# A first key block begun in the opening, a first convolution piece in the projection, and tables prepared later

## The chip, the cores and the metric

The kernel runs on one Trainium2 chip, on all eight of its cores at once; every core computes 64 of the 512 tokens of one encoder layer and shares nothing with the others while it runs. Each core has a tensor engine (PE; its weight loads are listed as PEld), a vector engine (DVE, VectorE), a scalar engine (ACT, ScalarE), a general engine (POOL, GpSimd), a queue engine that issues DMAs (SP), and 16 DMA engines. The metric is the device time of the slowest core, in microseconds (us). TensorE's granted clock is listed as a share of its full clock: 1.0 is 2.4 GHz, 0.5 is 1.2 GHz.

## What is computed

One layer: layer norm, a combined projection, windowed attention beside a Hyena operator (two gated long convolutions whose filters come from a small network), a group norm, the output projection, and a layer of single-neuron experts that are picked by product keys. The part around the change, cut:

```python
h = layer_norm(x, ln0_g, ln0_b)
proj = h @ w_in[l]                       # q, k, v, and three Hyena parts: v, x1, x2
attn = windowed_gqa(q, k, v, rel_bias, sink[l])
kf = implicit_filters_fft(S, ...)        # spectra of the filters
u = short_conv(hy, conv_w, conv_b)       # width 3, depthwise
v, x1, x2 = jnp.split(u, 3, axis=-1)
z = v
for o, gate in enumerate((x1, x2)):      # two long convolutions by FFT
    z = gate * fft_long_conv(z, kf[:, o], hy_bias[o])
mix = group_rms_norm(concat([attn, z]), mix_norm_g[l]) @ w_out[l]
h = layer_norm(alpha * h + mix, ...)
out = layer_norm(alpha * h + peer(h), ...)   # experts gathered by index
```

## The kernel before

The program has three stages, each a block of its own that all engines leave together through a barrier; behind it SP clears the semaphores of the stage that has ended before it issues anything of the next one.

**Opening** (to about 142 us): the filter network, the spectra of its filters, and the first layer norm, whose result stands transposed in `xs` (`h0T_split`), as a high part and a low remainder. It also loads and splits the first weights. Its last work on TensorE are 12 filler products (`keep_clock`, L271); its last DMA is the store of the last spectrum.

**Projection** (142 to 435 us): 44 blocks of weights in the order of `block_order`: first kv 0, q 0, kv 1, q 1, kv 2, q 2, kv 3, q 3 (block 0 to block 7), then sixteen hy blocks with own blocks (q, x2, out) between them. A wide block (kv with 320 columns, hy with 512) is 16 row groups of three matmuls (L922 to L924: high by high, high by low, low by high); an own block of q or out is 8 matmuls (L955, L956). Each block has two pieces of 512 KB. A piece goes through four hands: SP loads it into one of four buffers (L130), as soon as the piece four before it has been split; ScalarE writes the rounded high half (L140), for which the block three before must be done; VectorE writes the low half (L146); TensorE waits for both pieces of its block. Blocks 0 and 1 are split in the opening, and pieces 4 to 7 are loaded there. All engines walk through one list of tasks (`projection_tasks`); after a hy block there are a short convolution on ScalarE and VectorE (`conv`), and two tasks later its transposition to tokens on TensorE (`to_tokens`, L1017) and a copy by ScalarE (L1218) into `v_tok` or `x1_tok`.

VectorE prepares the tables of the short convolution (`prepare`, L1047 to L1059), for which seven small DMAs must have landed. Here this stands right behind the split of block 2, ahead of all other work of the stage, and ScalarE waits for it (`tables_ready`) before it takes up its first task. SP issues those seven DMAs first, and then the pieces from 8 on.

**Convolutions, mixing and experts** (435 us to the end): `LongConvs` works through steps of pieces and back transforms. A piece is 16 matmuls (L1301) of the table `dft` and `v_tok` into two banks of PSUM; ScalarE copies the even part (L1320), VectorE adds, subtracts and multiplies with a spectrum (L1326 to L1344). `dft` (1 MB) is loaded at the end of the projection, behind the last weights (L900). Later the experts' rows are gathered by index, from 578 us to the end.

## Time and profile before

| | us |
|---|---|
| runs shown | 992.35, 997.31 (median), 1037.66 |
| profiled execution, its time | 991.53 |
| its span, slowest core (core 2) | 990.0 |
| spans of the eight cores | 979.1 to 990.0 |
| TensorE, VectorE, ScalarE, GpSimd busy in the span | 554.1, 671.5, 262.1, 233.4 |
| HBM traffic | 240 GB/s over the span |

One run of the three, 1037.66, had a disturbed die and is compared with nothing. Times in the rows below are counted from the start of the core's span. A row by time reads: start, duration, engine, line, operation, what it writes and from what, how often; in brackets how long the engine had been idle before, and what ended the wait.

### The profile page before, as it was taken

How to read it: one execution, taken by the hardware profiler on the slowest of the kernel's cores; microseconds unless marked ns; L12 is line 12 of the kernel's file. 1: busy time of each engine (PE TensorE's matmuls, PEld its weight loads, DVE VectorE, ACT ScalarE, POOL GpSimd, SP SyncE). 2: the span in 40 equal slices, each digit the busy share in tenths (PEclk: the TensorE clock that was granted, in tenths of full speed). 3: DMA queues.
4: the chain of work that ended last, by engine and by line, in shares of the span. 5: the costliest groups of instructions: out<-in, count | busy, mean ns of one | idle time of the engine just before them, and what ended most of it. 6: DMA issues, size and time to landing. Idle time of an engine off the chain costs nothing.

```text
span 990.0 us, 9843 instructions; the slowest of 8 cores (979.1 to 990.0 us)
## 1 busy us (share of the span) xinstructions
PE 554.1 (56%) x2860; PEld 438.3 (44%) x2860; DVE 671.5 (68%) x964; ACT 262.1 (26%) x490; POOL 233.4 (24%) x180
## 2 busy tenths in 40 slices
PE   5888878899999999999996991000000000000004
PEld 3576667788877877778882660000000000000001
DVE  4788854555455355739875345997789778977866
ACT  1577632443444245521010031110011001100000
POOL 2356540000000000007752011341114111416510
PEclk9999989999999999999997995555555555555557
DMA  8646345844443535649639969999999999999995
GB/s 210 156 140 172 132 144 146 254 142 151 153 132 124 170 127 170 170 150 320 211 129 303 331 199 319 344 340 346 342 347 343 346 345 343 336 349 348 337 345 171
DMA packets 40969, 238.55 MB, mean 241 GB/s; under 512 B 5449, under 2 KB 10889, under 8 KB 28628
## 3 DMA queue, kind: packets, MB, share of 16 engines
q0 software_dynamic: 9968, 134.22, 39.4%
q1 hardware_dynamic: 30948, 103.70, 34.1%
q8 instruction: 24, 0.39, 0.2%
q14 instruction: 29, 0.24, 0.1%
HBM read 227.95 MB, written 9.96 MB: 240 GB/s over the span
## 4 chain that ended last, share of the span: by engine, by line
DMA 32%; PE 9%; DVE 8%; issue 5%; ACT 1%; DVEq 0%; POOL 0%; POOLq 0%; ACTq 0%
DMA expert_pair_work<-peer_uv,picks 19%; DMA expert_pair_work<-peer_uv,last_pick_rows 4%; DMA expert_pair_x<-peer_uv,picks 3%; DMA expert_pair_v<-peer_uv,picks 3%; DVE expert_sums L1973 3%; DMA expert_pair_w_out<-peer_uv,picks 3%; PE mixing_acc L1301 2%; PE mixing_acc L1312 2%; PE mixing_acc L1494 1%; PE mixing_acc L1667 1%; DVE products L1340 1%; DVE imaginary_part L1338 1%; DVE mixing_acc L1326 1%; DVE mixing_acc L1327 1%; DVE mixing_acc L1339 1%
## 5 line engine op out<-in xcount | busy, mean ns | idle before, releaser
L271 PE MATMUL mixing_acc<-ones_sb 128*128 128x128 f32 x62 | 9.2, 301 | 322.2 <-DVE expert_sums L1973 322.2
L271 PEld LDWEIGHTS mixing_acc<-ones_sb 128*128 128x128 f32 x62 | 8.2, 209 | 323.7 <-issue 323.7
L922 PE MATMUL in_acc<-h0T_split,in_w_split 128*128 128x512 f32 (+1 forms) x320 | 120.7, 377 | 8.8 <-DVE in_w_split L146 5.9
L146 DVE TENSOR_TENSOR in_w_split<-raw_weights,in_w_split 128x1024 fp32r<-128x1024 f32 x86 | 101.7, 1221 | 34.2 <-ACT in_w_split L140 33.8
L923 PE MATMUL in_acc<-h0T_split,in_w_split 128*128 128x512 f32 (+1 forms) x320 | 120.3, 376 | 0.0
L924 PE MATMUL in_acc<-h0T_split,in_w_split 128*128 128x512 f32 (+1 forms) x320 | 120.2, 376 | 0.0
L140 ACT ACTIVATE in_w_split<-raw_weights 128x1024 fp32r<-128x1024 f32 x88 | 89.0, 1052 | 27.9 <-DMA raw_weights<-w_in 25.4
L1359 POOL TENSOR_TENSOR products<-products,imaginary_part 128x512 f32<-128x512 f32 x15 | 19.1, 1274 | 323.3 <-DVE products L1340 323.3
L1923 DVE SCALAR_TENSOR_TENSOR expert_pair_work<-expert_pair_work,h 128x2048 f32<-128x2048 f32 x27 | 61.8, 2291 | 35.9 <-DMA expert_pair_work<-peer_uv,picks 35.9
L1947 ACT ACTIVATE expert_weights<-expert_dots 128x1 f32<-128x1 f32 x60 | 12.2, 203 | 272.1 <-DVE expert_pair_work L1923 126.5
L922 PEld LDWEIGHTS in_acc<-h0T_split,in_w_split 128*128 128x128 f32 x320 | 60.9, 190 | 21.1 <-issue 10.6
L547 PE MATMUL filter_spectrum_acc<-taps_sum_difference,filter_dft 128*128 128x256 f32 x256 | 62.7, 393 | 7.6 <-DVE spectrum_piece L647 7.6
L923 PEld LDWEIGHTS in_acc<-h0T_split,in_w_split 128*128 128x128 f32 x320 | 60.9, 190 | 10.1
L924 PEld LDWEIGHTS in_acc<-h0T_split,in_w_split 128*128 128x128 f32 x320 | 60.8, 190 | 10.0
L1973 DVE SCALAR_TENSOR_TENSOR expert_sums<-expert_pair_work,expert_weights,expert_sums 128x2048 f32<-128x2048 f32 x27 | 63.4, 2347 | 0.7 <-ACT expert_weights L1950 0.7
L1881 POOL DMA_INDIRECT expert_pair_work<-peer_uv,picks x27 | 35.1, 1300 | 120.8 <-DVE expert_sums L1973 119.6
L1071 DVE TENSOR_TENSOR edges<-edge_taps,in_acc 128x7 f32<-128x7 f32 x16 | 2.6, 163 | 87.2 <-ACT conv L1168 87.2
L1301 PE MATMUL mixing_acc<-v_tok,dft 128*128 128x256 f32 x256 | 56.1, 379 | 1.1 <-PEq L795 1.1
L547 PEld LDWEIGHTS filter_spectrum_acc<-taps_sum_difference,filter_dft 128*128 128x128 f32 x256 | 48.3, 195 | 17.6 <-issue 11.3
L1301 PEld LDWEIGHTS mixing_acc<-v_tok,dft 128*128 128x128 f32 x256 | 48.6, 190 | 7.9 <-issue 1.3
L1923 DVE SCALAR_TENSOR_TENSOR expert_pair_w_out<-expert_pair_w_out,h 128x2048 f32<-128x2048 f32 x16 | 36.6, 2289 | 17.5 <-DMA expert_pair_w_out<-peer_uv,picks 17.5
L1168 ACT ACTIVATE conv<-in_acc,tap_bias,taps 128x512 f32<-128x512 f32 x16 | 12.4, 778 | 101.5 <-PE in_acc L924 101.5
(311 smaller groups left out, 1239.5 us busy)
## 6 DMA issues: line engine op xcount, KB each, us to landing
raw_weights<-w_in SPq DMA_DIRECT2D x88, 512.0 KB, 5.5
spectra<-spectrum_piece SPq DMA_DIRECT2D x16, 512.0 KB, 3.3
filter_spectrum<-spectra SPq DMA_DIRECT2D x16, 512.0 KB, 5.2
h<-x SPq DMA_DIRECT2D x4, 1024.0 KB, 12.5
w_out_rows<-w_out SPq DMA_DIRECT2D x4, 1024.0 KB, 8.2
wq_in_Y<-peer_wq SPq DMA_DIRECT2D x4, 1024.0 KB, 11.7
wq_in_w_out<-peer_wq SPq DMA_DIRECT2D x4, 1024.0 KB, 17.1
w_pairs<-f_w SPq DMA_DIRECT2D x8, 256.0 KB, 7.8
```

Source lines behind the costliest of these rows:

```text
L140: act.activation(self.part(i, 0), self.raw[:, i % RAW, :], ACT.Copy).then_inc(self.hi_ready, 1)
L146: engine.tensor_tensor(self.part(i, 1), self.raw[:, i % RAW, :], self.part(i, 0).bitcast(F32), ALU.subtract).then_inc(self.lo_ready[i % 2], 1)
L547: mm = pe.matmul(piece_ps[:, i % 2, par, part * UNIT:(part + 1) * UNIT], dft[:, 2 * par + x, at:at + P], sums[:, u % 2, part, 2 * par + x, :],
L922: pe.matmul(out, hi, xs[:, 0, k, 0:cols], start=k == 0, stop=False)
L923: pe.matmul(out, hi, xs[:, 1, k, 0:cols], start=False, stop=False)
L924: mm = pe.matmul(out, lo, xs[:, 0, k, 0:cols], start=False, stop=k == KC - 1)
L1301: mm = pe.matmul(out[:, q, :], self.dft[:, 2 * par + x, part * 2 * P + j * P:part * 2 * P + (j + 1) * P], self.z_tok[:, 2 * par + x, self. ...
L1312: mm = pe.matmul(out[:, b, :], self.idft[:, f, b * P:(b + 1) * P], self.Y[:, c, f % 2, f // 2, b // 2, :], start=f == 0, stop=f == 3)
L1359: engine.tensor_tensor(im, im, self.im_part[:, m % 4, :, :], ALU.add).then_inc(self.im_ready, 1)
L1881: pool.indirect_dma_start(self.place(n).rearrange("p x c -> p (x c)"), None, a["peer_uv"], bass.IndirectOffsetOnAxis(self.routing.picks[:, ...
L1923: return dve.scalar_tensor_tensor(row, row, 1.0, self.h1[:, :], ALU.mult, ALU.mult, accum_out=self.dots[:, n:n + 1]).then_inc(self.dotted, 1)
L1973: dve.scalar_tensor_tensor(sums, self.place(n)[:, 1, :], self.weights[:, n:n + 1], sums, ALU.mult, ALU.add).then_inc(self.summed, 1)
```

## The change

1. **First key block.** The three-matmul loop becomes a function, `wide_products`. At the end of the opening TensorE no longer runs the 12 fillers; it waits for the weights of block 0 and the low parts of the norm, and runs row groups 0 to 8 of block 0 (27 matmuls) into PSUM bank 0. In the projection block 0 runs row groups 9 to 15. For this the eight PSUM banks are one tensor, `banks`, of the whole program instead of one by stage.
2. **First convolution piece.** The 16 matmuls of piece 0 are cut in two halves (`transform_half`) that TensorE runs at the end of the projection, into the banks that the convolutions then read. In the last stage TensorE only tells that piece 0 is there and begins with piece 1.
3. **Tables later.** `prepare` and ScalarE's wait for it move behind the task of block 4 (kv 2).
4. **Last transpositions.** The next to last `to_tokens` moves ahead of the last own block; the last one stands between the two halves of the piece.
5. ScalarE begins the last stage with a copy of one column into `routing.gates`.

```diff
+FIRST_ROWS = 9
+def wide_products(pe, w, xs, out, n, cols, rows):
+    for k in rows:
+        at = slice(k * P, (k + 1) * P)
+        hi, lo = w.block(n)[:, 0, at], w.block(n)[:, 1, at]
+        pe.matmul(out, hi, xs[:, 0, k, 0:cols], start=k == 0, stop=False)
+        pe.matmul(out, hi, xs[:, 1, k, 0:cols], start=False, stop=False)
+        mm = pe.matmul(out, lo, xs[:, 0, k, 0:cols], start=False, stop=k == KC - 1)
+    return mm
...
-            keep_clock(pe, taps_ps[:, 0, :], consts["ones"], 12)
+            w.wait_block(pe, 0)
+            pe.wait_ge(lo_ready, 4 * TT)
+            wide_products(pe, w, xs, taps_ps[:, 0, 0:WIN], 0, WIN, range(FIRST_ROWS))
...
+def transform_half(pe, out, dft, z_tok, c, j, par):
+    for part in range(2):
+        for x in range(2):
+            mm = pe.matmul(out[:, part, :], dft[:, 2 * par + x, part * 2 * P + j * P:part * 2 * P + (j + 1) * P],
+                           z_tok[:, 2 * par + x, c * UNIT:(c + 1) * UNIT], start=x == 0, stop=x == 1)
+    return mm
...
+    after[("kv", 2)] = [("tables", 0)]
+    last = len(block_order()) - 1
...
+        elif n == last - 1:
+            tasks.append(("to_tokens", 2 * HC - 2))
-    return tasks + [("to_tokens", 2 * HC - 2), ("to_tokens", 2 * HC - 1)]
+    return tasks + [("first_piece", 0), ("to_tokens", 2 * HC - 1), ("first_piece", 1)]
...
+                rows = range(FIRST_ROWS if n == 0 else 0, KC)
+                wide_products(pe, w, xs, acc[:, b % BANKS, 0:cols], n, cols, rows).then_inc(w.block_done, 1)
...
+                elif task == "first_piece":
+                    dft, dft_landed = conv_ahead[0], conv_ahead[2]
+                    if i == 0:
+                        pe.wait_ge(dft_landed, 16)
+                        pe.wait_ge(kept, 2)
+                    pe.wait_ge(done, 2 * HC - 1 + i)
+                    transform_half(pe, acc[:, i, :].rearrange("p (a c) -> p a c", a=2), dft, v_tok, 0, 0, i)
...
-            prepare()
             for task, i in TASKS:
...
+                elif task == "tables":
+                    prepare()
...
-            act.wait_ge(tables_ready, 1)
             for task, i in TASKS:
+                if task == "tables":
+                    act.wait_ge(tables_ready, 1)
...
+            pe.sem_inc(convs.u_ready, 1)
             for step, (kind, i) in enumerate(LongConvs.STEPS):
+                if step == 0:
+                    continue
...
+            act.activation(routing.gates[:, 0:1], consts["ones"][:, 0:1], ACT.Copy)
...
+        banks = whole.ps("banks", [P, 8, 512])
```

What stands in a row on TensorE where the opening ends and the projection begins, before (`taps_acc` and `in_acc` are banks of PSUM, `L322` and `L906` the way through the barrier):

```order
L547 MATMUL filter_spectrum_acc<-taps_sum_difference,filter_dft 128x256 x3
L271 MATMUL taps_acc<-ones_sb 128x128 x12
L322 UNCONDITIONAL_BRANCH
L906 UNCONDITIONAL_BRANCH [waits barrier_Pool_Activation_PE_DVE_SP_release]
L922 MATMUL in_acc<-h0T_split,in_w_split 128x320 [waits filters_w_in_lo_ready0,filters_w_in_lo_ready1]
L923 MATMUL in_acc<-h0T_split,in_w_split 128x320
L924 MATMUL in_acc<-h0T_split,in_w_split 128x320
```

and now (each bank is a part of `banks`; the three matmuls stand there nine times ahead of the barrier and seven times behind it):

```order
L557 MATMUL banks<-taps_sum_difference,filter_dft 128x256 x3
L323 MATMUL banks<-h0T_split,in_w_split 128x320 [waits filters_w_in_lo_ready0,filters_w_in_lo_ready1,norm0_lo_ready]
L324 MATMUL banks<-h0T_split,in_w_split 128x320
L325 MATMUL banks<-h0T_split,in_w_split 128x320
...
L334 UNCONDITIONAL_BRANCH
L927 UNCONDITIONAL_BRANCH [waits barrier_Pool_Activation_PE_DVE_SP_release]
L323 MATMUL banks<-h0T_split,in_w_split 128x320 [waits filters_w_in_lo_ready0,filters_w_in_lo_ready1]
```

The fillers are gone, and the first products of block 0 stand in their place.

On VectorE at the start of the projection, before:

```order
L1037 UNCONDITIONAL_BRANCH [waits barrier_Pool_Activation_PE_DVE_SP_release]
L146 TENSOR_TENSOR in_w_split<-raw_weights,in_w_split 128x1024 [waits filters_w_in_hi_ready] x2
L1047 TENSOR_SCALAR group_gain<-group_gain 128x16 [waits tables_landed,filters_bias_landed]
...
L1059 TENSOR_TENSOR attention_bias<-attention_bias,key_mask 128x1280
L146 TENSOR_TENSOR in_w_split<-raw_weights,in_w_split 128x1024 [waits edge_taps_ready,filters_w_in_hi_ready]
L146 TENSOR_TENSOR in_w_split<-raw_weights,in_w_split 128x1024 [waits filters_w_in_hi_ready] x15
```

and now:

```order
L1060 UNCONDITIONAL_BRANCH [waits barrier_Pool_Activation_PE_DVE_SP_release]
L147 TENSOR_TENSOR in_w_split<-raw_weights,in_w_split 128x1024 [waits filters_w_in_hi_ready] x12
L1071 TENSOR_SCALAR group_gain<-group_gain 128x16 [waits tables_landed,filters_bias_landed]
...
L1083 TENSOR_TENSOR attention_bias<-attention_bias,key_mask 128x1280
L147 TENSOR_TENSOR in_w_split<-raw_weights,in_w_split 128x1024 [waits edge_taps_ready,filters_w_in_hi_ready]
L147 TENSOR_TENSOR in_w_split<-raw_weights,in_w_split 128x1024 [waits filters_w_in_hi_ready] x5
```

Twelve splits, pieces 4 to 15, stand ahead of the tables now, where it was two; the split that waits for them (`edge_taps_ready`) is that of piece 16 instead of piece 6, on ScalarE as well.

On TensorE where the projection ends, before (`attn_split` are the own blocks, `conv` the transpositions to tokens, `v_tok,dft` the first piece):

```order
L955 MATMUL own_acc<-in_w_split,attn_split 128x512 [waits filters_w_in_lo_ready0,filters_w_in_lo_ready1]
...
L956 MATMUL own_acc<-in_w_split,attn_split 128x512
L1017 MATMUL conv_turned<-ident_sb,conv 128x128 [waits conv_done,conv_kept]
L1017 MATMUL conv_turned<-ident_sb,conv 128x128 x3
L1017 MATMUL conv_turned<-ident_sb,conv 128x128 [waits conv_done,conv_kept]
L1017 MATMUL conv_turned<-ident_sb,conv 128x128 x3
L795 UNCONDITIONAL_BRANCH
L2165 UNCONDITIONAL_BRANCH [waits barrier_Pool_Activation_PE_DVE_SP_release]
L1301 MATMUL mixing_acc<-v_tok,dft 128x256 [waits dft_landed]
L1301 MATMUL mixing_acc<-v_tok,dft 128x256 x31
```

and now:

```order
L1040 MATMUL banks<-ident_sb,conv 128x128 [waits conv_done,conv_kept]
L1040 MATMUL banks<-ident_sb,conv 128x128 x3
L970 MATMUL banks<-in_w_split,attn_split 128x512 [waits filters_w_in_lo_ready0,filters_w_in_lo_ready1]
...
L971 MATMUL banks<-in_w_split,attn_split 128x512
L767 MATMUL banks<-v_tok,dft 128x256 [waits dft_landed,conv_kept,conv_done]
L767 MATMUL banks<-v_tok,dft 128x256 x3
L1040 MATMUL banks<-ident_sb,conv 128x128 [waits conv_done,conv_kept]
L1040 MATMUL banks<-ident_sb,conv 128x128 x3
L767 MATMUL banks<-v_tok,dft 128x256 [waits conv_done]
L767 MATMUL banks<-v_tok,dft 128x256 x3
L820 UNCONDITIONAL_BRANCH
L2186 UNCONDITIONAL_BRANCH [waits barrier_Pool_Activation_PE_DVE_SP_release]
```

One transposition moved ahead of the last own block, and the wait for `dft` with eight rows of the first piece (each row of the order is two matmuls of the trace) moved ahead of the barrier.

## Rows read from the trace of the kernel before

**Rows 1.** By stage, core 2: length; busy PE, PEld, DVE, ACT, POOL; clock; DMA; GB/s

```profile
142.40:188.30 45.90, 39.17 (x225) 36.91 (x226) 19.22 (x22) 18.30 (x22) 1.75 (x2) 0.93 0.72 196
188.30:435.30 247.00, 241.94 (x1137) 194.54 (x1135) 130.26 (x226) 101.74 (x142) 0.00 (x0) 1.00 0.49 153
578.00:990.00 412.00, 31.61 (x192) 18.13 (x188) 320.57 (x339) 46.70 (x149) 105.53 (x71) 0.53 0.96 330
```

**Rows 2.** By time, core 2, around TensorE's longest wait

```profile
157.06 0.18 DVE L1047 TENSOR_SCALAR group_gain<-group_gain 128x16 f32<-128x16 f32 x1 [7.40 <-DMA group_gain<-mix_g]
158.02 1.48 DVE L1059 TENSOR_TENSOR attention_bias<-attention_bias,key_mask 128x1280 f32<-128x1280 f32 x1
159.93 0.44 ACT L1164 ACTIVATE kv<-in_acc 128x320 f32<-128x320 f32 x1 [11.58 <-DVE attention_bias L1059]
163.92 0.47 PE L955 MATMUL own_acc<-in_w_split,own_split 128*128 128x512 f32 x1 [3.79 <-DVE in_w_split L146]
```

**Rows 3.** By time, core 2: splits of weights and the first 512-column block

```profile
147.31 2.36 DVE L146 TENSOR_TENSOR in_w_split<-raw_weights,in_w_split 128x1024 fp32r<-128x1024 f32 x2 [7.83 <-ACT in_w_split L140]
166.35 1.06 ACT L140 ACTIVATE in_w_split<-raw_weights 128x1024 fp32r<-128x1024 f32 x1 [1.87 <-DMA raw_weights<-w_in]
171.22 1.06 ACT L140 ACTIVATE in_w_split<-raw_weights 128x1024 fp32r<-128x1024 f32 x1 [3.81 <-DMA raw_weights<-w_in]
184.61 1.06 ACT L140 ACTIVATE in_w_split<-raw_weights 128x1024 fp32r<-128x1024 f32 x1 [0.65 <-DMA raw_weights<-w_in]
188.29 0.39 PE L922 MATMUL in_acc<-h0T_split,in_w_split 128*128 128x512 f32 x1
```

**Rows 4.** By time, core 2: what SP issues

```profile
140.46 1.24 SPq L475 DMA_DIRECT2D spectra<-spectrum_piece  x1
149.99 0.36 SPq L130 DMA_DIRECT2D raw_weights<-w_in  x1
```

**Rows 5.** Weights of core 2: issue to landing, 118 to 200 us, then pieces 8 and 9

```profile
DMA to landing us min/median/max: 3.6/6.1/10.6
...
DMA to landing us min/median/max: 7.7/8.1/8.5
```

**Rows 6.** Busy time in the stretches of blocks 0 and 2, core 2

```profile
142.00:151.10 9.10, 8.66 (x49) 8.70 (x50) 2.36 (x2) 3.49 (x4) 2.02 (x2) 0.81 0.91 276
152.90:160.20 7.30, 7.23 (x49) 6.93 (x47) 2.33 (x7) 0.27 (x1) 0.00 (x0) 1.00 0.44 145
```

**Rows 7.** By time, core 2: TensorE's fillers at the end of the opening

```profile
136.69 2.84 PE L271 MATMUL taps_acc<-ones_sb 128*128 128x128 f32 x24
```

**Rows 8.** By time, core 2: the end of the projection

```profile
423.86 0.33 SPq L900 DMA_DIRECT2D dft<-dft  x1
432.17 0.40 PE L956 MATMUL own_acc<-in_w_split,attn_split 128*128 128x512 f32 x1
432.40 0.63 PE L1017 MATMUL conv_turned<-ident_sb,conv 128*128 128x128 f32 x4
434.71 0.60 ACT L1218 ACTIVATE x_tok<-conv_turned 128x512 f32<-128x512 f32 x1 [0.96 <-PE conv_turned L1017]
```

**Rows 9.** The chain that ended last, core 2: into the convolutions

```profile
435.76 3.71 PE mixing_acc L1301 x16
439.53 1.28 ACT L1320
441.53 0.70 DVE mixing_acc L1326
```

**Rows 10.** The table dft, core 2: issue to landing

```profile
DMA to landing us min/median/max: 6.4/6.4/6.4
```

**Rows 11.** By time, core 3: its first 512-column block

```profile
core 3 of [0, 1, 2, 3, 4, 5, 6, 7], span 988.2 us
183.68 0.39 PE L922 MATMUL in_acc<-h0T_split,in_w_split 128*128 128x512 f32 x1
```

**Rows 12.** Pieces 8 and 9 of core 3: issue time and landing

```profile
L130 SPq DMA_DIRECT2D raw_weights<-w_in x2: 363/366/368, 150.4 to 150.9; - x2
DMA to landing us min/median/max: 5.6/6.0/6.4
```

More of the change, by code:

```diff
@@ L314, in opening_tasks, with opening_stage @@
     return tasks + [("combine", 2 * UNITS - 1)]
[L317 removed]
+def wide_products(pe, w, xs, out, n, cols, rows):
[6 more added lines that the diff above has]
+    return mm
+def opening_stage(nc, early_at, prelude_at, w_at, a, xs, y_norm, consts, hidden, hidden_parts, bias, bias_landed, rcol, g_stored, w, banks):
     with Scope(nc, early_at) as early, Scope(nc, prelude_at) as pre, Scope(nc, w_at) as s:
@@ L832, in projection_stage @@
         ident_r = s.sb("ident_rounded", [P, P], F32R)
-        acc = s.ps("in_acc", [P, BANKS, 512])
-        own_acc = s.ps("own_acc", [P, 512])
-        S_ps = s.ps("scores", [P, 512])
-        T_ps = s.ps("turned_probs", [P, 512])
-        O_ps = s.ps("attn_out", [P, 512])
-        conv_ps = s.ps("conv_turned", [P, 512])
+        acc = banks[:, 0:BANKS, :]
+        own_acc, S_ps, T_ps, O_ps, conv_ps = (banks[:, BANKS + i, :] for i in range(5))
         attn_ready = s.sem("attn_split_ready")
@@ L917, in wide_block @@
                 cols = T if kind == "hy" else WIN
-                out = acc[:, b % BANKS, 0:cols]
-                for k in range(KC):
-                    rows = slice(k * P, (k + 1) * P)
-                    hi, lo = w.block(n)[:, 0, rows], w.block(n)[:, 1, rows]
-                    pe.matmul(out, hi, xs[:, 0, k, 0:cols], start=k == 0, stop=False)
-                    pe.matmul(out, hi, xs[:, 1, k, 0:cols], start=False, stop=False)
-                    mm = pe.matmul(out, lo, xs[:, 0, k, 0:cols], start=False, stop=k == KC - 1)
-                mm.then_inc(w.block_done, 1)
+                rows = range(FIRST_ROWS if n == 0 else 0, KC)
+                wide_products(pe, w, xs, acc[:, b % BANKS, 0:cols], n, cols, rows).then_inc(w.block_done, 1)
             def own_rows(q):
@@ L1039, in _ @@
             links = Chain(dve, chain)
+            assert big_index("hy", 2 * HC - 1) % BANKS == 1 and big_index("hy", 2 * HC - 2) % BANKS == 0
             def prepare():
@@ L1292, in piece @@
         out = self.banks("piece", m)
-        if m == 0:
-            pe.wait_ge(self.dft_landed, 16)
         if m >= self.NP:
             pe.wait_ge(self.gated, 4 * (c + 1))
-        for q in range(4):
-            par, part = q // 2, q % 2
-            for x in range(2):
-                mm = pe.matmul(out[:, q, :], self.dft[:, 2 * par + x, part * 2 * P + j * P:part * 2 * P + (j + 1) * P],
-                               self.z_tok[:, 2 * par + x, self.cols(c)], start=x == 0, stop=x == 1)
+        for par in range(2):
+            mm = transform_half(pe, out[:, 2 * par:2 * par + 2, :], self.dft, self.z_tok, c, j, par)
         mm.then_inc(self.u_ready, 1)
```

19 lines of the change are left out of this document (8 added, 11 removed).

## The prediction, made before the changed kernel was run

> **What bounds the kernel now.** I read the busy time by stage first, on the slowest core [rows 1]. The last stage, 578 to 990 us, gathers expert rows with the DMA engines 96% busy at 330 GB/s; nothing of it is edited, so it should start earlier or later as a whole. In the projection from 188.3 us on, TensorE is busy 241.94 of 247.0 us: it is the bound there, and what starts earlier at 188.3 leaves earlier at 435.3. Ahead of that, 142.4 to 188.3, it is busy only 39.17 of 45.90 us. So the edits have two places to act: the first eight blocks (four wide ones of 320 columns and four own ones in turn), and the step into the convolutions at 435 us.
>
> Next come the rows by time around the longest wait [rows 2]. VectorE prepares the convolution tables once the last table has landed (157.06), after 7.40 us idle; ScalarE, which waits for that, takes up the result of block 0 at 159.93 after 11.58 us; and TensorE starts block 3 at 163.92, after 3.79 us idle. In between no weight piece behind number 5 is split, and SP, which fills a buffer again only when the piece four before is split, has only pieces 8 and 9 under way, from 150 on [rows 4]. So the stall costs twice: TensorE has nothing for block 3, and the stream of weights stands still. After it the blocks wait for landings: ScalarE meets pieces 10 and 11 at 166.35 and 171.22, and piece 17, the last that the first 512-column block needs, at 184.61; that block starts at 188.29 [rows 3].
>
> **Part 1: nine of the 16 row groups of block 0 go into the opening.** They are 27 of its 48 matmuls. A block at full clock takes 7.2 us [rows 6], 7.05 up to the start of the next, or 0.147 a matmul, so 27 take 4.0 and the 21 left 3.1 us. They take the place of 12 filler matmuls begun at 136.69 [rows 7] and would end at 140.7. SP hides them: it is still issuing a store from 140.46 to 141.70 [rows 4], and TensorE enters the projection at 142.4. I cost them at nothing. At the lower of the two clock levels they would take 8.0 us and end at 144.7, and the stage would start 2.3 us later; that is the other end. The replaced block ran at a granted clock of 0.81 and took 8.66 us [rows 6], so some 1.5 us of slow clock may go too. Block 0 then ends at 145.5, block 1 (from 151.1 to 152.9 between the two stretches of [rows 6], 1.85 us) at 147.4. Block 2 can't start there: its pieces 4 and 5 are split until 149.67 [rows 3], and that chain (landing, table load, ScalarE, VectorE) is untouched. Of 4.0 us moved and 1.5 of slow clock, 2.3 come back as a new wait; block 2 begins at 149.8 instead of 152.9.
>
> **Part 2: the tables are prepared behind the fifth block.** ScalarE can now take up block 0 at 145.6 and split pieces 6 and 7 when they are there (issued by 140.4; a landing takes 3.6 to 10.6 us in this stretch [rows 5]), so by about 152.5, and SP issues pieces 10 and 11 at 151 to 153, ten us earlier. The wait for block 3 is gone. What is late next is the stream. Pieces 8 and 9 are issued at 150 as before, since SP's table loads stand ahead of them, and landed 7.7 and 8.5 us later [rows 5]: 157.7 for piece 8. From there it needs a spacing. Pieces 11 to 17 came in at (184.61 - 171.22) / 6 = 2.23 us; from piece 10, with its long gap, at 2.61 [rows 3]; the rate of the gather stage, 330 GB/s [rows 1], would be 1.59 us for 512 KB. I take 2.23, that of the same transfers in the same stage, and keep 1.59 and 2.61 as ends. Piece 17 then lands at 157.7 + 9 x 2.23 = 177.8.
>
> HBM Reference of the Trainium skill, Specifications (TRN2), gives each of two cores that share a stack some 358 GB/s; by an estimate from that page a piece takes 1.46 us and the stream would not bind. The rows of this stage (2.23 us) don't agree, so it is only a rival, below.
>
> Behind a landing stand ScalarE's half (1.06), VectorE's (1.22) and 0.1 of handing over: 2.4 us. And the moved preparation is now in the way: VectorE's seven operations, 157.06 to 159.50, 2.4 us [rows 2], stand behind the split of piece 15, and ScalarE waits for them ahead of pieces 16 and 17, with TensorE's first 512-column block behind those. Piece 15 lands 4.5 us before 17, at 173.3, and is split at 175.7; prepared at 178.1; ScalarE's two halves to 180.2, VectorE's to 181.5; the block at 181.8, against 180.2 without the preparation. So 181.8 instead of 188.29: **6.5 us gained**. TensorE alone would allow: piece 9 split at 161.5, then two wide and two own blocks, 2 x 7.05 + 2 x 1.85: 179.3, 9.0 gained. With 2.61 us it is 185.2, 3.1 gained.
>
> **Part 3: the end of the projection.** Before [rows 8, 9]: the last own block ends at 432.57, two turns of conv follow with a copy by ScalarE between and a last copy to 435.31; piece 0 runs 3.71 us from 435.76; only then ScalarE loads its table, 1.28 us from 439.53, and makes the even part; VectorE starts at 441.53. After: one turn (0.64) stands ahead of the last own block with its copy hidden; then half a piece (8 of 16 matmuls, 1.85), a turn (0.63), the other half (1.85), and 0.45 for the barrier: 432.57 + 0.64 + 4.33 + 0.45 = 438.0. ScalarE loads its table at once (1.28) and needs 0.9 for the small copy, the even part and the handing over: VectorE starts at 440.2, **1.3 us gained**. The matmuls are only moved; what is won is the copy, the table load and the round trips. The new wait on dft: issued at 423.86, landed 6.4 us later [rows 8, 10], 430.3, and reached by TensorE at 433.2, so nothing; at the 10.6 us of the slowest piece [rows 5] it costs 1.3, with the second turn and the barrier queued behind it. SP loads spectra 2 and 3 some 2 us later; VectorE needs them two whole pieces behind its start, so nothing.
>
> **Sum.** Core 2: 990.0 - 6.5 - 1.3 = 982.2. Core 3 spans 988.2 and began its 512-column blocks at 183.68 [rows 11]; its piece 8 landed 5.6 us behind 150.4 [rows 12], so 156.0 + 9 x 2.23 + 4.0 = 180.1, 3.6 gained, and 988.2 - 3.6 - 1.3 = 983.3. Core 3 becomes the slowest. The profiled execution took 991.53 for a span of 990.0, so 984.8. The fast runs shown, 992.35 and the median 997.31, lie 0.8 and 5.8 above that execution; I keep **985** and lean the range upward.
>
> **Rivals.** (a) The stream is no bound (1.5 us a piece). Core 2 starts at 179.3; core 3, by the same blocks behind its piece 9 (157.3 + 2.5 + 17.8), at 177.6, 6.1 gained: 988.2 - 6.1 - 1.3 + 1.5 = 982, or 980 where the end of the projection brings twice as much. For it: pieces 8 and 9 landed 1.3 us apart [rows 5]; against it: 2.2 us wherever four are under way. Chance 0.22. (b) The stream takes nearly all: at 2.6 us a piece core 3 begins at 183.4, 0.3 gained: 988.2 - 0.3 - 1.3 + 1.5 = 988. For it: core 2's mean from piece 10 on. Chance 0.18. (c) Slower than before: without the pause all eight cores stream from 150 on, and pieces come more slowly still. It decides where core 3 loses more than 3.1 us, 156.0 + 9 s + 4.0 = 186.8, at s = 2.98; at 3.5 us a piece the time is 996. For it: the gap of 4.87 us between pieces 10 and 11 [rows 3]; against it: the largest mean is 2.61. Chance 0.05. The forecast itself, a spacing near 2.2, has 0.55.
>
> Its own range is 982 to 988. With (a), (b), the better part of (c), and runs up to 6 us above the profiled one: 977 to 995. A change of 2% (20 us), about what a measurement of this kernel can tell from none, lies beyond all of these: faster 0.04, same 0.94, slower 0.02.
>
> **What would show it.** Right: no wait of ScalarE on the tables ahead of its first kv copy; TensorE idle some 2 us ahead of block 2 and not ahead of block 3; piece 10 issued by 153; the first 512-column block of core 2 near 182, waiting for piece 17; VectorE's first convolution operation 7.0 us behind the last own block, where it was 9.0. Wrong: the 27 matmuls at a low clock and a projection that starts behind 143; a wait on dft ahead of the half piece; landings spaced far from 2.2 us; a last stage longer than 412 us, which would give the gain back.

## The result, and the profile after

| | before | changed |
|---|---|---|
| median of all 11 runs each, us | 993.58 | 983.9 |
| lowest to highest, us | 988.77 to 1042.33 | 981.91 to 1040.79 |
| profiled execution: time, us | 991.53 | 983.34 |
| its span on the slowest core, us | 990.0 (core 2) | 981.7 (core 5) |
| mean span of the eight cores, us | 984.0 | 977.3 |

The ratio is 0.9901, 95% interval 0.988 to 0.9923: 1% faster, which is within 2%. The forecast was 985. (Runs in which one die was slower than the other, such as the 1040.79, are left out of every ratio and every mean of spans.)

The cores of the changed kernel in the profiled execution, span and mean granted clock:

```profile
core 2: 969.3 us, clock 0.798
core 3: 977.8 us, clock 0.797
core 5: 981.7 us, clock 0.796
```

Core 2, the slowest before, is now the fastest: which core comes last changes from one execution to the next. So stretches are compared below as means over the eight cores of a profiled execution, each worked out from the rows of that core. The projection's start is put 0.70 us behind the end of SP's last store of the opening, as in [rows 4] and [rows 1].

| mean over the cores, us | before | changed |
|---|---|---|
| start of the projection | 141.2 | 140.5 |
| from there to the first 512-column block | 40.6 (38.3 to 45.9) | 37.0 (35.3 to 38.9) |
| from that block to VectorE's first convolution operation | 254.8 | 251.95 |
| from there to the first gather | 135.5 | 136.0 |
| from there to the end | 411.9 | 411.9 |

Of the 6.7 us between the mean spans, 3.6 were won on the way to the first 512-column block, 2.85 up to the convolutions; 0.5 was given back ahead of the gathers, and 0.7 is an opening that was shorter in this execution. The last stage is moved as a whole. The slowest core by stage (columns as in [rows 1]):

```profile
141.29:179.97 38.68, 33.62 (x197) 31.66 (x198) 19.17 (x22) 18.38 (x22) 1.71 (x2) 0.96 0.81 231
179.97:423.30 243.33, 239.66 (x1113) 192.59 (x1112) 129.40 (x224) 100.27 (x139) 0.00 (x0) 0.99 0.52 150
569.00:981.70 412.70, 32.55 (x202) 18.68 (x198) 321.51 (x343) 46.72 (x149) 102.04 (x71) 0.53 0.96 329
```

TensorE has 27 matmuls fewer to do in the first stretch (33.62 us of work where core 2 had 39.17 before), and still waits 5 us of it: the stretch shrank by less than the work taken out and the stall together. (It is another core than in [rows 1]; core 5 itself took 39.9 us there before.) Where it waits now, by time, core 5 (L323 to L325 are the three products of a wide block, L141 and L147 the two halves of a split, L1071 to L1083 the tables):

```profile
134.97 0.50 PE L323 MATMUL banks<-h0T_split,in_w_split 128*128 128x320 f32 x1
138.97 0.31 PE L325 MATMUL banks<-h0T_split,in_w_split 128*128 128x320 f32 x1
139.77 0.82 SPq L485 DMA_DIRECT2D spectra<-spectrum_piece  x1
141.28 0.38 PE L323 MATMUL banks<-h0T_split,in_w_split 128*128 128x320 f32 x1 [2.00 <-PEq L334]
147.80 0.57 SPq L915 DMA_DIRECT2D group_gain<-mix_g  x1
148.48 0.83 SPq L131 DMA_DIRECT2D raw_weights<-w_in  x2
148.79 0.38 PE L323 MATMUL banks<-h0T_split,in_w_split 128*128 128x320 f32 x1 [2.36 <-DVE in_w_split L147]
```

The 27 matmuls take from 134.97 to 139.28 and end before SP's last store. Block 2 starts at 148.79 after 2.36 us of waiting for its split, and SP issues pieces 8 and 9 at 148.48, behind the last table. TensorE's waits in this stretch, in total, times and longest:

```profile
PE banks L323 <- DVE in_w_split L147: 5.1, 2, 2.7
PE banks L323 <- PEq L334: 2.0, 1, 2.0
```

The second wait for a split, 2.7 us, is ahead of block 4 and for pieces 8 and 9. Ahead of block 3, where [rows 2] had the stall of 3.79, there is none. Then the tables, core 5:

```profile
171.01 2.36 DVE L147 TENSOR_TENSOR in_w_split<-raw_weights,in_w_split 128x1024 fp32r<-128x1024 f32 x2 [2.30 <-ACT in_w_split L141]
173.29 0.17 DVE L1071 TENSOR_SCALAR group_gain<-group_gain 128x16 f32<-128x16 f32 x1
174.24 1.48 DVE L1083 TENSOR_TENSOR attention_bias<-attention_bias,key_mask 128x1280 f32<-128x1280 f32 x1
175.98 2.01 ACT L141 ACTIVATE in_w_split<-raw_weights 128x1024 fp32r<-128x1024 f32 x2 [4.12 <-DVE attention_bias L1083]
177.14 2.36 DVE L147 TENSOR_TENSOR in_w_split<-raw_weights,in_w_split 128x1024 fp32r<-128x1024 f32 x2 [1.42 <-ACT in_w_split L141]
179.97 0.39 PE L323 MATMUL banks<-h0T_split,in_w_split 128*128 128x512 f32 x1
```

Preparation, ScalarE's wait of 4.12 us and the split of pieces 16 and 17 stand ahead of the block at 179.97, as forecast. But TensorE has no idle time before that row: it came straight from block 7. Two chains end within half a microsecond of each other. So it is on the other cores: TensorE's idle time ahead of this block is 0.1 us or less on five cores and 0.4 to 0.8 on three, 0.2 in the mean.

The step into the convolutions, core 5, answering to [rows 8, 9] (L767 are the halves of the first piece, L1040 a transposition, L1347 VectorE's first convolution operation):

```profile
426.10 0.40 PE L971 MATMUL banks<-in_w_split,attn_split 128*128 128x512 f32 x1
426.44 1.97 PE L767 MATMUL banks<-v_tok,dft 128*128 128x256 f32 x8
428.24 0.63 PE L1040 MATMUL banks<-ident_sb,conv 128*128 128x128 f32 x4
428.71 1.89 PE L767 MATMUL banks<-v_tok,dft 128*128 128x256 f32 x8
430.86 1.28 ACT L2210 ACT_TABLE_LOAD   x1 [1.29 <-DVEq L820]
432.95 0.70 DVE L1347 TENSOR_TENSOR banks<-input_even,banks 128x512 f32<-128x512 f32 x1 [8.48 <-ACT input_even L1341]
```

From the end of the last own block (426.50) to VectorE 6.45 us; 6.27 on the seven other cores. Before, it was 9.0 on three cores and 10.6 to 10.7 on five. What sets the five apart is TensorE's granted clock over the first 4 us of piece 0 (columns as in [rows 1]); before, core 3 and core 2:

```profile
433.55:437.55 4.00, 4.00 (x11) 3.24 (x12) 0.00 (x0) 0.00 (x0) 0.00 (x0) 0.57 0.01 3
435.76:439.76 4.00, 4.00 (x19) 3.54 (x20) 0.00 (x0) 0.23 (x1) 0.00 (x0) 1.00 0.01 2
```

and in the changed kernel, core 5, over the two halves and the transposition between them:

```profile
426.44:430.60 4.16, 4.16 (x21) 3.40 (x20) 0.00 (x0) 1.19 (x2) 0.00 (x0) 1.00 0.24 99
```

### The profile page after: what moved, and what is told of

It reads as the page before. It is cut to its first block, busy times and chain, and to the rows that moved or that the text cites. A ratio compares the mean times of both kernels' runs of the same rounds, so it can differ in the third digit from the quotient of the medians.

```text
span 981.7 us, 9803 instructions; the slowest of 8 cores (969.3 to 981.7 us)
## 1 busy us (share of the span) xinstructions
PE 548.1 (56%) x2836; PEld 432.2 (44%) x2836; DVE 671.7 (68%) x964; ACT 262.6 (27%) x491; POOL 228.5 (23%) x180
## 4 chain that ended last, share of the span: by engine, by line
DMA 31%; PE 13%; DVE 7%; issue 5%; DVEq 0%; POOL 0%; ACT 0%; POOLq 0%; ACTq 0%
DMA expert_pair_work<-peer_uv,picks 11%; DMA expert_pair_w_out<-peer_uv,picks 9%; DMA expert_pair_v<-peer_uv,picks 6%; DMA expert_pair_x<-peer_uv,picks 5%; PE banks L767 4%; DVE expert_sums L1994 3%; PE banks L1333 3%; PE banks L1515 1%; PE banks L1688 1%; PE banks L272 0%; DVE products L1361 0%; PE banks L2024 0%; PE banks L2029 0%; PE banks L1611 0%; PE banks L1439 0%
## 5 line engine op out<-in xcount | busy, mean ns | idle before, releaser
L272 PE MATMUL banks<-ones_sb 128*128 128x128 f32 x122 | 17.8, 308 | 324.1 <-DVE expert_sums L1994 322.0
L272 PEld LDWEIGHTS banks<-ones_sb 128*128 128x128 f32 x122 | 16.6, 219 | 327.1 <-issue 327.1
L147 DVE TENSOR_TENSOR in_w_split<-raw_weights,in_w_split 128x1024 fp32r<-128x1024 f32 x86 | 101.9, 1221 | 38.5 <-ACT in_w_split L141 38.0
L323 PE MATMUL banks<-h0T_split,in_w_split 128*128 128x512 f32 (+1 forms) x320 | 121.3, 379 | 10.2 <-DVE in_w_split L147 8.2
L325 PE MATMUL banks<-h0T_split,in_w_split 128*128 128x512 f32 (+1 forms) x320 | 120.8, 378 | 0.0
L324 PE MATMUL banks<-h0T_split,in_w_split 128*128 128x512 f32 (+1 forms) x320 | 120.8, 377 | 0.0
L141 ACT ACTIVATE in_w_split<-raw_weights 128x1024 fp32r<-128x1024 f32 x88 | 89.2, 1053 | 34.7 <-DMA raw_weights<-w_in 28.1
L323 PEld LDWEIGHTS banks<-h0T_split,in_w_split 128*128 128x128 f32 x320 | 61.1, 191 | 23.1 <-issue 12.5
L1902 POOL DMA_INDIRECT expert_pair_work<-peer_uv,picks x27 | 38.3, 1417 | 120.0 <-DVE expert_sums L1994 118.9
L557 PE MATMUL banks<-taps_sum_difference,filter_dft 128*128 128x256 f32 x256 | 60.8, 384 | 8.7 <-DVE spectrum_piece L659 7.6
L324 PEld LDWEIGHTS banks<-h0T_split,in_w_split 128*128 128x128 f32 x320 | 61.0, 191 | 10.2
L325 PEld LDWEIGHTS banks<-h0T_split,in_w_split 128*128 128x128 f32 x320 | 61.1, 191 | 10.2
L767 PE MATMUL banks<-v_tok,dft 128*128 128x256 f32 x256 | 56.5, 380 | 0.5 <-PEq L820 0.5
L557 PEld LDWEIGHTS banks<-taps_sum_difference,filter_dft 128*128 128x128 f32 x256 | 47.1, 190 | 18.0 <-issue 12.2
L767 PEld LDWEIGHTS banks<-v_tok,dft 128*128 128x128 f32 x256 | 48.4, 190 | 7.7 <-issue 1.3
L1944 DVE SCALAR_TENSOR_TENSOR expert_pair_w_out<-expert_pair_w_out,h 128x2048 f32<-128x2048 f32 x16 | 36.7, 2293 | 16.2 <-DMA expert_pair_w_out<-peer_uv,picks 16.2
L1194 ACT ACTIVATE conv<-banks,tap_bias,taps 128x512 f32<-128x512 f32 x16 | 12.4, 777 | 99.0 <-PE banks L325 99.0
## 6 DMA issues: line engine op xcount, KB each, us to landing
wq_in_Y<-peer_wq SPq DMA_DIRECT2D x4, 1024.0 KB, 10.7
```

Of the source, the lines that this page charges most:

```text
L141: act.activation(self.part(i, 0), self.raw[:, i % RAW, :], ACT.Copy).then_inc(self.hi_ready, 1)
L147: engine.tensor_tensor(self.part(i, 1), self.raw[:, i % RAW, :], self.part(i, 0).bitcast(F32), ALU.subtract).then_inc(self.lo_ready[i % 2], 1)
L272: pe.matmul(bank[:, 0:P], ones[:, :], ones[:, :], start=True, stop=True)
L323: pe.matmul(out, hi, xs[:, 0, k, 0:cols], start=k == 0, stop=False)
L324: pe.matmul(out, hi, xs[:, 1, k, 0:cols], start=False, stop=False)
L325: mm = pe.matmul(out, lo, xs[:, 0, k, 0:cols], start=False, stop=k == KC - 1)
```

## The experiments

All ratios are to the kernel before, on the same chip. "Way" is the mean time from the projection's start to the first 512-column block in the profiled execution; "end" is the time from the last own block to VectorE's first convolution operation.

| kernel | chip | way, us (range) | end, us | ratio [95%] |
|---|---|---|---|---|
| changed, again | A | 36.7 (34.5 to 37.7) | 6.3 | 0.9905 [0.9876, 0.9934] |
| part 1 undone | A | 36.9 (35.5 to 37.2) | 6.3 | 0.9912 [0.9879, 0.9945] |
| tables early | A | 39.9 (37.7 to 43.0) | 6.3 | 0.9972 [0.9947, 0.9998] |
| first piece late | A | 36.1 (35.3 to 37.8) | 9.0 x5, 10.6 x3 | 0.9954 [0.9931, 0.9976] |
| tables behind piece 19 | B | 36.1 (33.9 to 40.0) | 6.3 | 0.9928 [0.9905, 0.9952] |
| and function table first | B | 36.6 (35.5 to 38.0) | 6.3 | 0.9938 [0.9918, 0.9959] |
| and pieces 8 to 11 first | B | 37.6 (34.7 to 40.2) | 6.3 | 0.9950 [0.9931, 0.9968] |
| before, long fillers | B | 39.7 (38.5 to 42.8) | 10.7 x8 | 1.0010 [0.9989, 1.0031] |
| changed, third time | C | 36.1 (35.0 to 38.2) | 6.3 | 0.9936 [0.9921, 0.9950] |
| tables spread | C | 34.4 (33.5 to 37.2) | 6.3 | 0.9909 [0.9892, 0.9926] |
| tables spread, part 1 undone | C | 36.5 (35.5 to 37.4) | 6.3 | 0.9923 [0.9905, 0.9940] |
| before, short fillers | C | 39.3 (38.0 to 42.3) | 9.1 to 9.2 | 0.9989 [0.9977, 1.0001] |

On chip B the times are longer: the kernel before has a median of 1004.35 there, 1.2 to 1.5% above the 992.9 on A and 989.18 on C, nearly all of it from the convolutions to the gathers: 148 us from VectorE's first convolution operation to the first gather, 136 on the others. Its times are not set against those of A and C, and the changed kernel itself was not run there.

### The changed kernel as base, and each part undone

The base:

> The changed kernel once more, as the base for the three that undo a part, on the same chip and beside the same runs of the kernel before. A ratio to before of 0.988 to 0.992. In the trace the stretch from the start of the projection to the first 512-column block takes 36 to 39 us on each core (38 to 46 before), and VectorE's first convolution operation comes 6.3 us behind the last own block on all eight cores.

The ratio came out so, 0.9905, and the end too. The way is 34.5 us on one core and 36.3 to 37.7 on the others. The mean of the cores' spans is 977.6 (before: 984.1).

Part 1 undone:

```diff
-FIRST_ROWS = 9
+FIRST_ROWS = 0
...
-            w.wait_block(pe, 0)
-            pe.wait_ge(lo_ready, 4 * TT)
-            wide_products(pe, w, xs, taps_ps[:, 0, 0:WIN], 0, WIN, range(FIRST_ROWS))
+            keep_clock(pe, taps_ps[:, 0, :], consts["ones"], 12)
```

> Part 1 undone: block 0 is worked off whole in the projection, the 12 fillers stand in the opening again. Theory (pieces 8 and 9, then TensorE's own blocks bind the way to the first 512-column block; part 1 alone is mostly given back as a wait for block 2): block 0 ends 3 to 4 us later, the 2.0 us of waiting ahead of block 2 and most of the 1.2 us ahead of block 4 vanish, and the first 512-column block starts 1 to 2 us later than in the changed kernel; the time 1 to 2 us above it. Rival (part 1 is worth its 27 matmuls): 4 us later, time 4 us above. Rival (worth nothing): no difference.

The way is 36.9 against 36.7, and the mean of the spans 978.4 against 977.6 (standard errors 0.35 and 0.2). This is nearer to the rival that it is worth nothing than to 1 to 2 us. The reason stands in the profile, core 4 over its way and all that TensorE waited for in it:

```profile
142.49:179.59 37.10, 37.10 (x224) 35.77 (x225) 19.04 (x22) 18.32 (x22) 1.75 (x2) 0.95 0.75 240
PE banks L323 <- PEq L334: 3.2, 1, 3.2
```

The only wait is the one for the start of the stage. Without part 1 TensorE is busy 37.10 of 37.10 us. With part 1 it has 4 us less to do and waits them away for pieces 4, 5, 8 and 9. (Both lose about as much to a low clock, below.) Both kinds of way come out at 37.

Part 2 undone, the tables early:

```diff
-    after[("kv", 2)] = [("tables", 0)]
...
+            prepare()
             for task, i in TASKS:
...
+            act.wait_ge(tables_ready, 1)
             for task, i in TASKS:
-                if task == "tables":
-                    act.wait_ge(tables_ready, 1)
```

> Part 2 of the change undone: the tables are prepared and waited for ahead of all work of the stage, as before; the rest as changed. Theory (the stall of ScalarE on the tables is what cost most): ScalarE waits 5 us or more on the tables, TensorE waits for block 3 again, piece 10 is issued near 160, and the first 512-column block starts as late as before, 39 to 41 us behind the projection's start on most cores, 3 to 4 us later than in the changed kernel; the time 3 to 5 us above it. Rival (the stream alone sets the start, tables or no tables): within 1 us of the changed kernel.

Theory held in the mean: the way is 3.2 us longer (39.9; three of the eight cores lie within 39 to 41), the mean of the spans 981.9, 4.3 above the base. Waits of ScalarE and TensorE, core 4:

```profile
ACT kv L1187 <- DVE attention_bias L1082: 8.0, 1, 8.0
PE banks L969 <- DVE in_w_split L147: 3.2, 1, 3.2
```

ScalarE waits 8.0 us for the tables again, and TensorE 3.2 us for the split of block 3 (L969 is an own block).

The end of the projection undone:

```diff
-        elif n == last - 1:
-            tasks.append(("to_tokens", 2 * HC - 2))
-    return tasks + [("first_piece", 0), ("to_tokens", 2 * HC - 1), ("first_piece", 1)]
+    return tasks + [("to_tokens", 2 * HC - 2), ("to_tokens", 2 * HC - 1)]
...
-            act.activation(routing.gates[:, 0:1], consts["ones"][:, 0:1], ACT.Copy)
```

> The parts at the end of the projection undone: the first convolution piece runs in the last stage, both transpositions at the end, no small copy of ScalarE; the rest as changed. Theory (round trips, a table load and, on some cores, TensorE's clock): VectorE's first convolution operation stands 9.0 us behind the last own block on cores where the piece runs at a granted clock of 1.0 and 10.6 us where it runs at 0.57 to 0.62, against 6.3; 0.6 of that is the transposition that the changed kernel has ahead. The time 2 to 4 us above the changed kernel. Rival (by my sum, without the clock): 1.3 us.

The mean of the spans is 980.7, 3.1 above the base, so the theory's 2 to 4 and not 1.3. (Points 2, 4 and 5 of the change are undone together; what each is worth alone was not tried.) Two of the three cores with 10.6 us and one with 9.0 over the piece's first 4 us, cores 4, 7 and 0:

```profile
421.49:425.49 4.00, 4.00 (x11) 3.30 (x12) 0.00 (x0) 0.00 (x0) 0.00 (x0) 0.59 0.01 2
...
427.48:431.48 4.00, 4.00 (x11) 3.20 (x12) 0.00 (x0) 0.00 (x0) 0.00 (x0) 0.57 0.01 3
...
429.48:433.48 4.00, 4.00 (x19) 3.54 (x20) 0.00 (x0) 0.23 (x1) 0.00 (x0) 1.00 0.01 2
```

The parts, numbered as in the prediction, are worth 0.8, 4.3 and 3.1 us of mean span (standard errors 0.4 to 0.5), together 8.2; the change as a whole is worth 6.5 on this chip. The 1.7 us between are about twice the standard error of that difference, and where they come from was not tried.

### What makes the clock fall at the first piece

```diff
                     mm.then_inc(conv_turned, 1)
+                    if i >= 2 * HC - 2:
+                        keep_clock(pe, O_ps, consts["ones"], 8)
```

on the kernel before:

> The kernel before, with eight filler products of TensorE behind each of the last two transpositions, in the two gaps of 0.9 and 1.1 us ahead of the first convolution piece. They write into a bank that nobody reads any more. Theory (the gaps let the granted clock of that piece fall to 0.57 on five of eight cores, where it costs 1.7 us): with the gaps filled the clock is 1.0 on all eight cores, and VectorE's first convolution operation stands 9.0 to 9.3 us behind the last own block on all, where it was 9.0 or 10.6; the mean of the cores' spans falls by 1 us, the time by 0 to 1.7. Rival (the fall has another cause): still 10.6 on about half of the cores.

By the number expected this missed: 10.7 us on every core. But the clock was 1.0 through the piece, and the loss is the fillers' own length, core 0:

```profile
423.64 1.95 PE L271 MATMUL attn_out<-ones_sb 128*128 128x128 f32 x16
425.43 0.64 PE L1017 MATMUL conv_turned<-ident_sb,conv 128*128 128x128 f32 x4
425.90 1.95 PE L271 MATMUL attn_out<-ones_sb 128*128 128x128 f32 x16
```

Eight fillers are 16 rows and 1.95 us, put into gaps of 0.9 and 1.1. So with four in place of eight:

> The kernel before, with four fillers behind each of the last two transpositions instead of eight: each filler is two rows of 0.12 us in the trace, so eight were 1.95 us long where the gaps are 0.9 and 1.1, and held the piece up by themselves. Theory (the low granted clock of the first convolution piece comes from the gaps): granted clock 1.0 on all eight cores through the piece, and VectorE's first convolution operation 9.0 to 9.3 us behind the last own block on all eight. Rival: 10.6 us on two or more cores.

All eight cores stand at 9.1 to 9.2 us; the clock over the piece's first 4 us is 1.00 on all eight, as on core 0:

```profile
428.62:432.62 4.00, 4.00 (x19) 3.54 (x20) 0.00 (x0) 0.23 (x1) 0.00 (x0) 1.00 0.01 3
```

The mean of the spans falls by 1.4 us (981.0 to 979.6), with nothing else changed. The two gaps are what lets the clock fall on about half of the cores; without them no core shows it.

### What binds the way to the first 512-column block

The tables still later:

```diff
-    after[("kv", 2)] = [("tables", 0)]
+    after[("kv", 3)] = [("tables", 0)]
```

> The changed kernel with the preparation of the tables two blocks later still, behind the split of piece 19. It stands no longer ahead of the first 512-column block. Theory (since piece 10 TensorE's own blocks bind nearly as late as the preparation; TensorE waits only 0.3 us in the mean ahead of that block): the block starts 0 to 0.5 us earlier, the time is that of the changed kernel within 1 us. Rival (the sum of the prediction: the stream binds, and the preparation stands between it and TensorE): the block starts 2.4 to 3 us earlier, behind piece 17 by 2.7 us, and the time falls as much.

The way is 36.1, within the 36.1 to 37.0 of the three profiles of the changed kernel; 2.4 us less would have been 34.6 or below. Those three were taken on other chips; on chip B the kernel before, with fillers at its end, has a way of 39.7, where it is 40.6 and 39.3 on the others. TensorE waits ahead of the first 512-column block on no core. So the preparation costs next to nothing where the change put it, since TensorE's own blocks end at the same time.

The function table first:

```diff
+            act.activation(ident_r[:, :], consts["ident"][:, :], ACT.Copy).then_inc(ident_ready, 1)
             for n in range(2, SLOTS):
                 w.high(act, n)
-            act.activation(ident_r[:, :], consts["ident"][:, :], ACT.Copy).then_inc(ident_ready, 1)
```

> As the run with the tables behind piece 19, and ScalarE begins the projection with the copy of the identity, which was behind the splits: it loads its function table while it waits for piece 4. Theory: the 1.28 us of the load no longer stand between the landing of piece 4 and block 2; block 2 starts 1.28 us earlier; pieces 8 and 9 are issued at most 0.2 us earlier, since SP is still issuing the table DMAs until then, so the first 512-column block gains under 0.5 us. Rival (the load is what holds all that follows): 1.3 us earlier throughout.

As the theory has it: block 2 starts 0.95 us earlier than in the run before (7.11 us behind the projection's start, now 6.16), and the way gains nothing (36.6). Pieces 8 and 9 still stand behind the tables in SP's queue. With those pieces ahead:

```diff
+            w.load(sp, 2 * RAW, 3 * RAW)
             sp.dma_start(taps[:, :, :], a["conv_w"]).then_inc(tables, 16)
...
-            w.load(sp, 2 * RAW, 2 * w.n)
+            w.load(sp, 3 * RAW, 2 * w.n)
```

> As the run with the early function table, and SP issues pieces 8 to 11 ahead of the seven table DMAs. Theory (part 1 brings nothing because pieces 4, 5, 8 and 9 come too late; what makes them come earlier turns its 4 us into time): piece 8 is issued 2 us earlier, the wait of TensorE ahead of block 2 falls by 1.3 us, that ahead of block 4 to under 0.5, and the first 512-column block starts 34 to 35.5 us behind the projection's start, against 36.7; the time 1 to 2 us below the changed kernel. Rival (the stream of pieces binds behind that): no more than 0.5 us.

The theory fell: piece 8 is issued 5.5 us behind the last store of the opening instead of 7.9, and yet the way is 37.6 (the mean of the spans, 989.4, is that of the two runs before it, 989.6 and 989.3). Issue to landing on the core with the longest way, core 3, of the pieces 8 to 11, and of the pieces 12 to 15 that now stand behind the tables:

```profile
DMA to landing us min/median/max: 6.5/6.9/7.3
...
DMA to landing us min/median/max: 9.9/10.7/10.8
```

In the mean of the eight cores pieces 12 to 15 took 8.7 us to land, where the same pieces took 5.6 in the run before, with the tables ahead of pieces 8 and 9. TensorE's longest wait moved on to block 6 on six of the eight cores. The seven tables are small (320 floats a partition at most, 24 times 3 in `taps`, 16 in `group_gain`). They cost SP's time, the 2.4 us by which piece 8 is issued earlier without them, and here also that of the transfers behind them. Pieces 8 and 9 show no such second cost: with the tables ahead of them they took 6.6 us in the run before, and 7.0 in this one, with no table ahead.

DMA: Bandwidth & Descriptors of the Trainium skill, Specifications, says that a transfer wants 512 bytes or more for line rate. All tables but one have rows shorter than that, so the direction agrees; the 3 us on pieces 12 to 15 are this run's own number. So the tables were spread, one ahead of each of pieces 12 to 18:

```diff
...
+            for i, (dst, src) in enumerate(small):
+                sp.dma_start(dst, src).then_inc(tables, 16)
+                w.load(sp, 3 * RAW + i, 3 * RAW + i + 1)
+            w.load(sp, 3 * RAW + len(small), 2 * w.n)
...
```

The base on this chip:

> The changed kernel once more, as the base of the next two on one chip. The first 512-column block 36 to 37.5 us behind the projection's start in the mean of the cores, TensorE waiting 1 to 3 us ahead of block 2 and up to 2.6 us ahead of block 4; VectorE's first convolution operation 6.3 us behind the last own block on every core.

It came out so (36.1), but for one core that waited only 0.6 us ahead of block 2. The spread tables:

> The changed kernel with the tables prepared behind piece 19, ScalarE's function table loaded first, pieces 8 to 11 issued first, and then one of the seven table DMAs ahead of each of pieces 12 to 18. Theory (the small packets of the seven tables, issued together, hold up whatever stands behind them: pieces 8 to 11 land 6.5 to 8 us after their issue with the tables ahead of them, pieces 12 to 15 did 8.3 to 8.9 us when the tables stood ahead of those, against 5 to 6 us else; spread, they are hidden in the stream): every piece from 8 on lands 5 to 7 us after its issue, and the first 512-column block starts 34 to 35.5 us behind the projection's start; the mean of the cores' spans falls by 1 to 2.5 us against the changed kernel. Rival (the packets cost the stream as much, wherever they stand): no earlier than 36 us, no gain.

The way is 34.4 against 36.1, and the mean of the spans 972.3 against 974.1 (standard errors 0.4 and 0.3). The ratio to before is 0.9909 where the changed kernel has 0.9936 on this chip; their intervals just overlap, so by the slowest core the two are not told apart. Not all was as expected: pieces 14 and 15 took 8.0 and 8.5 us in the mean. And the gain has two sources. Pieces 8 and 9 land 1.5 us earlier behind the projection's start; and TensorE, which waits for less, has a wide block at a low granted clock on two cores instead of six, which by the lengths of these blocks is some 0.9 of the 1.8 us. And with part 1 taken out of it:

> As the run with the tables spread, and part 1 undone (block 0 whole in the projection, 12 fillers in the opening). Theory (without part 1 TensorE's own four wide and four own blocks need 37 us and bind): the first 512-column block 36.5 to 37.5 us behind the projection's start, 1.5 to 3 us later than with part 1; so part 1 is worth that once the pieces come early. Rival (part 1 is worth under 1 us here too).

The way is 36.5, 2.1 us longer, the mean of the spans 975.2, 2.9 higher. Busy time over the way, core 4, with part 1 and without:

```profile
138.65:172.12 33.47, 31.86 (x197) 30.20 (x198) 17.15 (x14) 18.03 (x21) 1.75 (x2) 1.00 0.89 264
```

```profile
141.40:177.53 36.13, 35.81 (x224) 34.08 (x225) 16.97 (x14) 17.35 (x20) 1.75 (x2) 1.00 0.86 233
```

TensorE waits 1.6 and 0.3 us. Where the weights come early, the 4 us that part 1 takes out are worth 2 to 3; in the change as made, under 1.

## Why the prediction was right, and where it was not

**The forecast** of 985 stands 1.1 above the median and 1.7 above the profiled execution. Two of its steps were shown: the stall on the tables cost most on the way to the first 512-column block (the run with the tables early gives 3.2 us of it back), and the last stage moved as a whole. The step between them, that the stream of weights and then the preparation bind next, was not borne out: TensorE's own blocks end as late, and moving the preparation away gains nothing. That the sum came so near is in part luck: a stream taken too slow, a loss of clock left out and a gain at the end of the projection taken too small partly cancel.

**Part 1.** The 27 matmuls took 4.3 us of the opening at full clock, hidden by SP's store, and came back as a wait ahead of block 2: 2.36 on core 5 and 2.1 in the mean, forecast 2.3. That they bring nothing by themselves was implied by a sum in which they have no term; undoing them shows it. But the 1.5 us of slow clock that might have gone too did not go, they moved. On six of the eight cores one wide block of this stretch (0, 2 or 4) starts behind a wait of TensorE of 1.8 to 2.8 us and runs at a granted clock of 0.65 to 0.81, part of it at the lower level (0.50 from 150 to 153 us on core 3). On core 5 this is block 4, behind its wait of 2.7 us; block 2, behind 2.36 us, ran at 1.00 (columns as in [rows 1]):

```profile
148.79:156.07 7.28, 7.28 (x49) 7.28 (x50) 2.43 (x2) 1.06 (x1) 0.00 (x0) 1.00 0.93 231
160.61:169.43 8.82, 8.82 (x49) 8.82 (x50) 4.75 (x4) 3.09 (x3) 0.00 (x0) 0.81 0.92 253
```

Summed up from the lengths of the wide blocks this costs 1.3 us in the mean of the cores, against 1.15 with part 1 undone and 0.8 before.

**Part 2: the spacing was mis-sized, and TensorE binds as well.** I took 2.23 us a piece; from piece 8 to 17 it was 1.94 in the mean, against 2.73 before. Measured on core 3: piece 8 at 156.26, piece 17 at 172.54, so 1.81 a piece, and the block 5.62 behind that, at 178.16, where 4.0 behind and 180.1 were forecast. The stream was 3.5 us faster, and 1.6 of it brought nothing, so the two errors partly cancel. The preparation (171.69 to 174.12 on core 3; it begins 2.4 us behind the landing of piece 15 on seven cores) does keep the splits of pieces 16 and 17 waiting after they have landed. But TensorE came straight from block 7, and with the tables out of the way the block is no earlier: the 1.6 us that the sum charged to the preparation are not lost to it. In mechanism this is nearer to rival (a), in which TensorE binds behind piece 9. By its working the block stands 2.5 + 17.8 = 20.3 us behind that landing; on core 3 it was 20.6 (157.56 to 178.16), on the eight cores 20.4 to 23.1, with the most where a wide block ran at a low clock. The sign named for core 2, a block near 182 that waits for piece 17, did not come: it stood at 173.08 with no idle time ahead of it, and only 4.6 us of that are an earlier start of its projection.

Rival (a) was also set beside HBM Reference of the Trainium skill, Specifications (TRN2), by which I had estimated 1.46 us a piece. In the mean the pieces did not come as fast; where they follow each other without a gap, they land 1.2 to 1.6 us apart (on core 4 pieces 8 to 11 at 157.17, 158.72, 159.96 and 161.17). My reading of the mean of 1.94, argued from rows and not tried by itself: four buffers, each taken for 5.7 us of transfer and 2.4 of splitting, give (5.7 + 2.4) / 4 = 2.0. By this reading the stream is held by the round trip of its buffers, not by the rate of the memory; no run had more buffers.

**Part 3 was mis-sized: 1.3 forecast, 2.85 measured** in the mean from the first 512-column block to VectorE. One part is the step itself: VectorE starts 6.3 us behind the last own block, not 7.0, mostly since the matmuls overlap where I added them up. The other is missing from the sum altogether: on five of eight cores the piece ran at a granted clock of 0.57 to 0.62, where core 2, from which I took all durations, had 1.0. That is 1.7 us on each of the five; filling the gaps in the kernel before brings it back. The step alone gained 3.7 us in the mean (10.0 to 6.3), of which 0.64 pays for the transposition moved ahead of the last own block. Some of the rest was lost on the way there: from the first 512-column block to the last own block cores 1, 4, 5 and 6 take 1.65 us longer than the other four, with a granted clock of 0.55 behind a wait of 1.8 us for a split (core 4, 375.10 to 378.60). Core 2 has the same wait and keeps 1.00; why is open.

**The last stage** kept its 411.9 us. Between VectorE's first convolution operation and the first gather 0.5 us was given back; it is there in all runs with the early piece (135.97 to 136.13 on chips A and C) and not in those without (135.4 to 135.5). What makes it was not tried.

**The slowest core.** That core 3 would come last was wrong. In nine executions of the changed kernel the last was core 0, 1, 2, 4, 5 or 7: one profile doesn't tell it.

## What to carry to other kernels

Work taken off an engine is worth something only as far as its next input is there: look at what the engine will wait for behind the moved work, and bring that forward with it. A stall that hides a second chain of almost the same length pays only up to that chain, so two limits within a microsecond are to be stated as two. And durations taken from one core carry that core's clock: read the granted clock of the same stretch on every core before one is used.

## What the runs showed of the hardware

- In one run, seven small table loads of 16 to 1280 bytes a partition went with 512-KB pieces landing about 3 us later when issued right behind them (8.7 us for pieces 12 to 15 in the mean of the cores, 5.6 in the run before it on the same chip). Ahead of pieces 8 and 9 the same loads showed none of it (6.6 with them, 7.0 without). Spread among the pieces they cost less, but not nothing: pieces 12 to 18 took 6.5 us in the mean, where the changed kernel on that chip has 5.4.
- Two gaps on TensorE of 0.9 and 1.1 us, with a transposition of 0.7 us between them, were followed by a granted clock of 0.57 to 0.62 on 8 of 16 cores (the kernel before and the first piece late). With the gaps filled it was 1.0 on all 16 cores of the two filler runs, and 1.0 in the changed kernel, in which the products follow each other.
- Waits of 1.8 to 2.8 us on TensorE were followed by a granted clock of 0.65 to 0.81 over the next wide block on six of eight cores of the changed kernel, at 1.5 us or more each. Not every such wait was: block 2 of core 5, behind 2.36 us, kept 1.00.
- The kernel before took 1.2 to 1.5% longer on one of three chips, some 12 us of it between VectorE's first convolution operation and the first gather.
